# Modulation projections from unsplit float32 blocks, spread over the array's column groups

**Profiler page.** One profiled execution on the slowest core, in us unless ns is written; L12 is line 12 of the kernel. 1 busy time (PEld: TensorE's weight loads), 2 busy tenths in 40 slices (PEclk: granted clock), 3 DMA queues, 4 the chain that ended last, 5 costly groups with the idle time before them and its releaser, 6 DMA issues.

```text
span 2085.9 us, 24116 instructions
## 1 busy us (share of the span) xinstructions
PE 1917.8 (92%) x8966; PEld 1510.0 (72%) x8966; DVE 1389.5 (67%) x1202; ACT 1103.0 (53%) x974; POOL 419.1 (20%) x144
## 2 busy tenths in 40 slices
PE   4899897999999996877899999999999999999997
PEld 1577785677777774767677778777777777777776
DVE  4656665544444457854787878778878787777776
ACT  3544423323333233353566667666676676666764
POOL 0110214100101103002122221222122222221221
PEclk9999998999999998998799999999999999999999
DMA  8344232343434442311588888889889989888884
GB/s 313 116 152 170 102 116 81 119 148 136 136 131 151 139 143 96 130 41 46 209 339 324 332 346 317 342 318 339 338 320 334 337 328 342 313 350 329 321 335 165
DMA packets 70281, 476.87 MB, mean 229 GB/s; under 512 B 7723, under 2 KB 9228, under 8 KB 16348
## 3 DMA queue, kind: packets, MB, share of 16 engines
q1 hardware_dynamic: 66864, 467.69, 60.4%
q10 hardware_dynamic: 2108, 4.38, 0.6%
q0 software_dynamic: 1264, 4.20, 0.6%
HBM read 475.20 MB, written 1.05 MB: 228 GB/s over the span
## 4 chain that ended last, share of the span: by engine, by line
issue 42%; PE 37%; POOL 11%; DVE 6%; ACT 2%; ACTq 1%; POOLq 0%; DVEq 0%
POOL wlo L1969 11%; PE ps L524 10%; PE ps L525 9%; PE ps L526 9%; PE ps L539 2%; PE ps L540 2%; DVE wlo L1433 1%; PE ps L553 1%; ACTq L1077 1%; ACT whi L1051 1%; PE ps L892 1%; PE ps L874 1%; POOL ssum L1986 1%; DVE tmp L1581 1%; DVE res L1693 0%
## 5 line engine op out<-in xcount | busy, mean ns | idle before, releaser
L1433 DVE TENSOR_TENSOR wlo<-raw,whi 128x2048 fp32r<-128x2048 f32 (+2 forms) x381 | 930.1, 2464 | 306.8 <-ACT whi L1051 306.6
L1051 ACT ACTIVATE whi<-raw 128x2048 fp32r<-128x2048 f32 (+2 forms) x457 | 850.0, 1871 | 490.8 <-PE ps L526 307.7
L1969 POOL TENSOR_TENSOR wlo<-raw,whi 128x2048 fp32r<-128x2048 f32 (+1 forms) x76 | 349.7, 4601 | 1472.9 <-ACT whi L1051 1472.9
L970 PE MATMUL ps<-whi,ghi 128*128 128x512 f32 x896 | 365.6, 408 | 36.5 <-POOL wlo L1969 31.6
L971 PE MATMUL ps<-wlo,ghi 128*128 128x512 f32 x896 | 355.4, 397 | 0.0
L972 PE MATMUL ps<-whi,glo 128*128 128x512 f32 x896 | 355.3, 397 | 0.0
L524 PE MATMUL ps<-hhi,whi 128*128 128x512 f32 (+1 forms) x784 | 292.8, 373 | 21.0 <-DVE hlo L1510 14.6
L525 PE MATMUL ps<-hlo,whi 128*128 128x512 f32 (+1 forms) x784 | 288.9, 368 | 0.0
L526 PE MATMUL ps<-hhi,wlo 128*128 128x512 f32 (+1 forms) x784 | 288.3, 368 | 0.0
L970 PEld LDWEIGHTS ps<-whi,ghi 128*128 128x128 f32 x896 | 169.1, 189 | 92.5 <-POOL wlo L1969 52.5
L972 PEld LDWEIGHTS ps<-whi,glo 128*128 128x128 f32 x896 | 169.0, 189 | 41.1
(11 more groups left out here) (279 smaller groups left out, 1952.1 us busy)
## 6 DMA issues: line engine op xcount, KB each, us to landing
raw<-w_moe SPq DMA_DIRECT2D x337, 1024.0 KB, 5.5
raw<-w_ffn SPq DMA_DIRECT2D x33, 1024.0 KB, 4.9
raw<-w_ada SPq DMA_DIRECT2D x24, 1024.0 KB, 5.3
raw<-w_ffn SPq DMA_DIRECT2D x24, 768.0 KB, 4.2
raw<-w_in SPq DMA_DIRECT2D x10, 1024.0 KB, 5.9
raw<-w_oin SPq DMA_DIRECT2D x9, 1024.0 KB, 4.9
raw<-w_ffn SPq DMA_DIRECT2D x12, 512.0 KB, 3.7
raw<-w_out SPq DMA_DIRECT2D x4, 1024.0 KB, 5.4
```

The lines of the kernel that those rows point to most:

```text
L970: mm(ps[bank][:], ghi[:, k], w[0], start=(k == 0), stop=False)
L1051: return nc.scalar.activation(dst, src, ACT.Copy, scale=scale)
L1433: vv.tensor_tensor(wlo[:, j % SPLIT, 0:n], raw[:, slot, 0:n], whi[:, j % SPLIT, 0:n].bitcast(F32), ALU.subtract).then_inc(raw_free[slot], 1)
L1969: gp.tensor_tensor(wlo[:, j % SPLIT, 0:n], raw[:, slot, 0:n], whi[:, j % SPLIT, 0:n].bitcast(F32), ALU.subtract).then_inc(raw_free[slot], 1)
```

**Timings so far.**

- median of 3 runs (lowest, highest): 2089.53 us (2089.2, 2090.94)
- span of the profiled execution: 2085.9 us
- TensorE busy: 1917.8 us, 92%
- VectorE busy: 1389.5 us, 67%
- ScalarE busy: 1103.0 us, 53%
- TensorE busy, 0 to 104 us: 64 us
- TensorE busy, 104 to 200 us: 96.0 of 96 us
- TensorE busy, 500 to 700 us: 200 of 200 us

**Computes.**

```python
def ada_params(cond, w, b):               # w: 1024 x 6144
    m = jax.nn.silu(cond) @ w + b
    return jnp.split(m[..., None, :], N_MOD, axis=-1)

def modulate(x, g, shift, scale):
    return rms_norm(x, g) * (1 + scale) + shift

# even layer
p = modulate(s, norm1, sh1, sc1) @ w_in        # Hyena convolution and Fourier mixing follow
s = s + g1 * (concat(y_h, y_f) @ w_out)
s = s + g2 * swiglu(modulate(s, norm2, sh2, sc2), ffn_wg, ffn_wu, ffn_wd)
# odd layer: modulate, windowed attention and gated convolution, w_out, then top-2-of-8 expert SwiGLU
```

**Patch.** Modulation blocks (`PLAIN`) are no longer split: TensorE reads them from `raw` and frees the slot itself. The other blocks are numbered anew among themselves (`order_of`) for the `whi` and `wlo` buffers and for the counters `hi_made` and `used`. The stationary operand is 32 columns of `scond`, float32: the two conditions of row tile k and 30 columns behind them (zeros or later tiles' conditions), whose results are not used. Row tile k goes to column group k % 4 and accumulates into its own 32 partitions of the bank; `rows` is copied at 128 partitions, and `pick` adds the four groups.

```diff
+PLAIN = {ada_at(i) for i in range(ADA)} | {J_FFN + n for n, kind in enumerate(FFN_KINDS) if kind in MOD_TILES}
+
+def order_of(j):
+    return j - sum(i < j for i in PLAIN)
...
-        scond = sb("scond", [P, KT, 2])
-        sc4 = sb("sc4", [P, KT, 4], F32R)
-        rows = sb("rows", [4, 2, CHUNK])
-        pick = sb("pick", [4, 2])
+        scond = sb("scond", [P, 48])
+        rows = sb("rows", [P, 2, CHUNK])
+        pick = sb("pick", [P, 2])
...
             def modulation(j, tiles, bank, turn=0, per=0):
 
-                wait_block(j, turn, per)
+                slot, uses = block_at(j, turn, per)
+                pe.wait_ge(raw_loaded[slot], uses * 16)
                 for i, k in enumerate(tiles):
                     at = slice(i * CHUNK, (i + 1) * CHUNK)
-                    mm(ps[bank][0:4, :], sc4[:, k, :], whi[:, j % SPLIT, at], start=(k == 0), stop=False)
-                    m = mm(ps[bank][0:4, :], sc4[:, k, :], wlo[:, j % SPLIT, at], start=False, stop=(k == KT - 1))
-                m.then_inc(used, 1)
+                    g = 32 * (k % 4)
+                    m = mm(ps[bank][g:g + 32, :], scond[:, 2 * k:2 * k + 32], raw[:, slot, at], start=(k < 4), stop=(k >= 4),
+                           tile_position=(0, g))
+                m.then_inc(raw_free[slot], 1)
...
             def until(j_end):
                 while done[0] < j_end:
                     j = done[0]
-                    split(j, n=width_of(j))
+                    if j not in PLAIN:
+                        split(j)
                     done[0] += 1
...
-            def copy_rows(bank, buf, block, cols):
-                act.wait_ge(used, block)
+            def copy_rows(bank, buf, slot, uses, cols):
+                act.wait_ge(raw_free[slot], uses)
                 if cols is not None:
                     act.wait_ge(cols_made, cols)
-                copy(rows[:, buf], ps[bank][0:4, :]).then_inc(rows_made, 1)
+                copy(rows[:, buf], ps[bank][:]).then_inc(rows_made, 1)
...
-            vv.tensor_tensor(pick[:], ident[0:4, 0:2], ident[0:4, 2:4], ALU.add).then_inc(setup, 1)
+            vv.tensor_reduce(pick[:], ident[:].rearrange("p (g c) -> p c g", g=4)[:, 0:2, :], AX.X,
+                             ALU.add).then_inc(setup, 1)
```

More of the change, by code:

```diff
@@ L315, in build @@
         zeroed = sem("zeroed")
-        silu_c = sem("silu_c")
         f_ps = sem("f_ps")
@@ L449, in half @@
             return ap.rearrange("p (s t) -> p s t", s=2)
-        def split_block(j):
-            return whi[:, j % SPLIT, :], wlo[:, j % SPLIT, :]
         @block.sync
@@ L531, in weights @@
             def weights(j, at):
-                return whi[:, j % SPLIT, at:at + P], wlo[:, j % SPLIT, at:at + P]
+                n = order_of(j) % SPLIT
+                return whi[:, n, at:at + P], wlo[:, n, at:at + P]
             def modulation(j, tiles, bank, turn=0, per=0):
-                wait_block(j, turn, per)
+                slot, uses = block_at(j, turn, per)
+                pe.wait_ge(raw_loaded[slot], uses * 16)
                 for i, k in enumerate(tiles):
                     at = slice(i * CHUNK, (i + 1) * CHUNK)
-                    mm(ps[bank][0:4, :], sc4[:, k, :], whi[:, j % SPLIT, at], start=(k == 0), stop=False)
-                    m = mm(ps[bank][0:4, :], sc4[:, k, :], wlo[:, j % SPLIT, at], start=False, stop=(k == KT - 1))
-                m.then_inc(used, 1)
+                    g = 32 * (k % 4)
+                    m = mm(ps[bank][g:g + 32, :], scond[:, 2 * k:2 * k + 32], raw[:, slot, at], start=(k < 4), stop=(k >= 4),
+                           tile_position=(0, g))
+                m.then_inc(raw_free[slot], 1)
             def even_modulation(i):
@@ L596, in _ @@
             mm(ps[0][0:64, 0:L], w12[0:33, 0:64], zt[:], start=True, stop=True).then_inc(f_ps, 1)
-            pe.wait_ge(silu_c, 1)
+            pe.wait_ge(act_s, 1)
             for i in (0, 1):
@@ L961, in rhs @@
                 def rhs(j, at):
-                    return whi[:, j % SPLIT, at:at + CHUNK], wlo[:, j % SPLIT, at:at + CHUNK]
+                    n = order_of(j) % SPLIT
+                    return whi[:, n, at:at + CHUNK], wlo[:, n, at:at + CHUNK]
                 def chunk_in(c, first, bank):
@@ L1054, in split @@
                 slot, uses = block_at(j, turn, per)
+                at, step = order_of(j), order_of(j + per) - order_of(j)
                 act.wait_ge(raw_loaded[slot], uses * 16)
-                if per or j >= SPLIT:
-                    act.wait_ge(used, turn * per + (j - SPLIT + 1) if per else j - SPLIT + 1)
-                copy(whi[:, j % SPLIT, 0:n], raw[:, slot, 0:n]).then_inc(hi_made, 1)
+                if per or at >= SPLIT:
+                    act.wait_ge(used, turn * step + (at - SPLIT + 1) if per else at - SPLIT + 1)
+                copy(whi[:, at % SPLIT, 0:n], raw[:, slot, 0:n]).then_inc(hi_made, 1)
             done = [0]
@@ L1078, in _ @@
             act.wait_ge(c_vec, 16)
[L1079 to L1082, removed]
-            def copy_rows(bank, buf, block, cols):
-                act.wait_ge(used, block)
+            act.wait_ge(zeroed, 1)
+            nc.scalar.activation(scond[:, 0:16], col("cond", 0, 16), ACT.Silu).then_inc(act_s, 1)
+            def copy_rows(bank, buf, slot, uses, cols):
+                act.wait_ge(raw_free[slot], uses)
                 if cols is not None:
                     act.wait_ge(cols_made, cols)
-                copy(rows[:, buf], ps[bank][0:4, :]).then_inc(rows_made, 1)
+                copy(rows[:, buf], ps[bank][:]).then_inc(rows_made, 1)
             def even_rows(c):
-                copy_rows(6, c % 2, ada_at(2 * c + 1) + 1, c - 1 if c >= 2 else None)
+                copy_rows(6, c % 2, *block_at(ada_at(2 * c + 1)), c - 1 if c >= 2 else None)
             def filter_sine(i):
@@ L1172, in _ @@
                 until(win_at(n // 2) + 3)
-                act.wait_ge(*((used, win_at(n // 2) + 1) if n % 2 else (w_ps, n // 2 + 1)))
+                act.wait_ge(*((used, order_of(win_at(n // 2)) + 1) if n % 2 else (w_ps, n // 2 + 1)))
                 if n == 6:
@@ L1227, in _ @@
             for j in range(WOUT):
-                act.wait_ge(used, wout_at(j) + 1)
+                act.wait_ge(used, order_of(wout_at(j)) + 1)
                 until(J_LATE + (8, 9, 10, 12)[j])
@@ L1233, in _ @@
             even_rows(ADA // 2 - 1)
-            norm_scale(1, sq, T, J_FFN, emod, 24)
+            norm_scale(1, sq, T, order_of(J_FFN), emod, 24)
             def silu(turn):
@@ L1244, in split_a, with odd_rows @@
                     copy(ahi[:, q], sil[:, q]).then_inc(ff_hi, 1)
-            def odd_rows(pair, block):
-                copy_rows(7, 0, block, pair + ADA // 2)
+            def odd_rows(pair, slot, uses):
+                copy_rows(7, 0, slot, uses, pair + ADA // 2)
             until(J_FFN + 3)
-            act.wait_ge(used, J_FFN + 1)
+            act.wait_ge(used, order_of(J_FFN) + 1)
             silu(0)
-            until(J_FFN + 4)
             split_a(0)
@@ L1255, in _ @@
             with act.Fori(0, FF_PAIRS - 1) as r:
[L1256 to L1259, removed]
+                odd_rows(r, *block_at(J_BODY - 1, r, 6))
+                split(J_BODY + 2, r, 6)
+                act.wait_ge(used, r * 3 + (order_of(J_BODY) + 1))
                 silu(r * 2 + 2)
-                for x in range(4, 8):
-                    split(J_BODY + x, r, 6, width_of(J_BODY + x))
+                split(J_BODY + 4, r, 6)
+                split(J_BODY + 6, r, 6)
                 split_a(r * 2 + 2)
-            odd_rows(FF_PAIRS - 1, J_TAIL)
+            odd_rows(FF_PAIRS - 1, *block_at(J_TAIL - 1))
             done[0] = J_TAIL + 2
@@ L1270, in _ @@
             norm_root(2, rstd, T)
-            odd_rows(FF_PAIRS, J_OWIN)
+            odd_rows(FF_PAIRS, *block_at(J_OWIN - 1))
             until(J_OWIN + 2)
-            norm_scale(2, sq, T, J_TAIL + 1, omod, 0)
+            norm_scale(2, sq, T, order_of(J_TAIL) + 1, omod, 0)
             def qk_root(y):
@@ L1282, in _ @@
                 if n < 6 or (n - 6) % 3 == 0:
-                    act.wait_ge(*((used, J_OWIN + n // 2 + 1) if n % 2 else (q_ps, n // 2 + 1)))
+                    act.wait_ge(*((used, order_of(J_OWIN) + n // 2 + 1) if n % 2 else (q_ps, n // 2 + 1)))
                 src = ps[n % 4]
@@ L1303, in _ @@
                     qk_root(2)
-            act.wait_ge(used, J_OWOUT)
+            act.wait_ge(used, order_of(J_OWOUT))
             act.wait_ge(s_y, 4)
@@ L1351, in _ @@
             for j in range(OWOUT):
-                act.wait_ge(used, J_OWOUT + j + 1)
+                act.wait_ge(used, order_of(J_OWOUT) + j + 1)
                 until(min(J_OWOUT + j + 4, J_MOE))
@@ L1357, in _ @@
             norm_root(3, rstd, L)
-            norm_scale(3, sq, L, J_MOE, omod, 24, full=ht)
+            norm_scale(3, sq, L, order_of(J_MOE), omod, 24, full=ht)
             act.wait_ge(r_sub, 1)
@@ L1376, in result_hi @@
```

(47 more changed lines are left out.)

**Estimate beforehand.** TensorE, with hardly any idle time between about 100 and 770 us, was taken to bound the kernel. With overlap, 20 + 24 + 10 + 4 = 58 us saved gave about 2032 us, range 2012 to 2077.

**After the run.** The edit saved 1.4% of the run time.

The kernel after takes 2062.8 us (2061.91 to 2063.3, four runs), against 2089.36 us for the kernel before, timed beside it: a ratio of 0.986, 95% interval 0.9845 to 0.9875. That is 26.6 us faster. The prediction had a gain of 58 us, and a range of 2012 to 2077 us.

The account below looks back on a forecast made before the run.

Parts of the forecast that it names:

- The overlap of the column groups: In a modulation block, four tiles in four column groups cost one matmul and a stagger, about 0.6 us instead of 1.84.
- The price of a float32 tile: On TensorE, one unsplit float32 matmul of 512 columns takes 0.45 us, read from line 874's eight in 3.60 us.
- Sixteen blocks of the even layer: Modulation blocks of four tiles in the even layer save 1.2 us each with overlap, 20 us together.
- TensorE has hardly any idle time: Between about 100 and 770 us, the change is worth the TensorE time it takes out or puts in.
- The odd layer's twelve units of 3, 3 and 2 tiles: Modulation tiles in the odd layer: 3.7 us a unit before, 1.7 after with overlap, saving 24 us.
- The start: Before the input projection, without VectorE's 2.2 us splits before each pair of blocks, work comes some 10 us earlier; loads limit it.
- The end of the feed-forward part: A split of 2.5 us and two modulation blocks no longer stand ahead of the norm: about 4 us saved.
- splits dropped beside a busy TensorE: Splits removed elsewhere, away from the start and the feed-forward part's end, bring nothing.
- The case without overlap: Column groups work one after another, four tiles cost 1.8 us, and the whole gain is 14 us: 2075 us.
- The strongest way to slower: A narrow float32 matmul takes 0.9 us a tile, unoverlapped, adding 86 us: 2162 us; slower in all had chance 0.08.

**Why the prediction was right in direction and twice too large.**

The time fell by 26.6 us, from 2089.36 to 2062.8 us. The main cause is that the column groups work side by side. A modulation block holds four row tiles of 128 x 512 weights (in the odd layer three or two). Four unsplit float32 tiles in four groups take 1.00 us of TensorE, where the split ones, two fp32r matmuls a tile, took 1.84 us. With the same unsplit tiles all in one group, a tile took 0.86 us and the kernel 2146.7 us, slower than before the change by 2.5%. So reading the blocks unsplit costs TensorE time, and only the overlap turns it into a gain. What the overlap would bring to split blocks was not measured. The Trainium skill ("TensorEngine Tiling (Array Packing)", Key Properties) says that tiles of the array can work in parallel, and in its Theoretical Speedup gives up to 4 times for a dimension of 32 or less. The traces agree: three tiles took 2.70 us in one group and 0.99 us in three.

The prediction had 2032 us with overlap and 2075 us without. The groups did overlap, and yet the time came out between the two; that it lies in the range of 2012 to 2077 us owes more to the range spanning both cases than to the sum. Point by point:

- The overlap of the column groups, which no row of before showed, was put as the likelier case. It held.
- The price of a float32 tile was the step that failed. It was read as 0.45 us, from a row of eight float32 matmuls of the attention in 3.60 us. Those eight rows are four matmuls, as a float32 matmul leaves two rows. Line 874 stands for 16 matmuls in the code, four in each of four groups of heads, and the trace of the kernel before counts 32 rows:

```profile
L874 PE MATMUL ps<-kpad,qt x32: 592/592/668, 895.1 to 928.5; 128*128 128x512 f32 x32
```

- A tile therefore takes 0.86 us. An overlapped block was sized at about 0.6 us and took 1.0, or 1.2 us with the longer steps at its two ends. The two stages that hold these blocks account for 27 of the 31 us by which the gain fell short. With one pass a tile (the weights' upper halves as bfloat16, the lower bits left out) a block took 0.33 us and the kernel 2035.6 us, close to the 2032 us forecast.
- Sixteen blocks of the even layer were to save 20 us. They saved 11: 7.6 us in the input projection and 3.4 us from there to the feed-forward part. That TensorE has hardly any idle time held before 228 us and behind 361 us; between them it stood idle for 20.7 of 133 us.
- The odd layer's twelve units of 3, 3 and 2 tiles were to save 24 us. They saved 6.3: 1.5 us ahead of the feed-forward loop and 4.8 us in it. A block takes 1.2 us however few tiles it holds, so two tiles, 0.93 us before, became dearer; one turn of the loop, with one unit in it, went from 37.76 to 37.34 us.
- The start was to save 10 us and saved 5.5. The splits did leave the chain, but TensorE then waited 7.2 us for the filter's tables, which landed at 38.3 us beside ten blocks of weights, nine of them modulation blocks. Behind the wait its granted clock was 0.50 (1.2 GHz), and the four matmuls that had waited took 5.5 us, against 2.8 us for four of the same form at 1.00. The prediction said that the loads limit the gain and did not price it. With all blocks from the fifth on held back behind the tables, the tables landed at 26.2 us, the input projection began 12.5 us earlier and the kernel took 2048.7 us.
- The end of the feed-forward part was to save 4 us and saved 3.9, by the split and the two modulation blocks ahead of the norm.
- That splits dropped beside a busy TensorE bring nothing held: VectorE lost 107 us of work and the span only 24.7.
- The case without overlap was given as 2075 us, a little faster than before. With all tiles in one group it measured 2146.7 us, since 0.45 us a tile was too low here too. The strongest way to slower, 0.9 us a tile without overlap and 2162 us, had that tile price nearly right; but in the kernel after the groups overlap, so it did not come about.

The stages sum to 5.5 + 11 + 6.3 + 3.9 = 26.7 us ahead at the odd layer's input projection. Some 2 us of it are given back by the first expert matmul. TensorE's waits in that stretch are the same as before; its busy time is 154.7 us instead of 153.1, and the granted clock of its first 53 us was 0.85 instead of 0.89, which points to the clock and is not shown by a run.

**What to carry to other kernels.**

Before one matmul's price is read from a group of rows, count the calls in the code against the rows: an operation that leaves two rows costs twice the step. Narrow products with different moving data were cheap side by side in column groups (1.00 us for four) and dear one behind the other (0.86 us each), so fill all the groups: a block of two tiles cost as much as one of four. When the work ahead of a wait goes, look at what else the wait would have been for; here it was a load that landed late beside blocks not needed yet, and the matmuls that waited did not even read it.

**What the runs showed of the hardware.**

A float32 matmul of 512 columns left two rows of 0.43 us each at a granted clock of 1.00, 0.86 us in all; an fp32r one left one row, with a step of 0.23 us. Column groups overlapped so well that two, three or four float32 tiles took the same 0.98 to 1.00 us, and two or four bfloat16 tiles the same 0.33 us. The bfloat16 weights were read with a stride, as the upper half of each float32 word, and four tiles of 512 columns still took 0.33 us; no run reads them without the stride. Between matmuls of 128 columns, the steps into and out of a block of 32 columns were 0.31 and 0.34 us instead of 0.23.
